# Output projection and final norm over 400 and 144 tokens in place of 272 and 272

**Trace summary.** The page is one execution under the profiler, slowest core; times in us unless marked ns, Lnnn a source line. Parts: engine busy times, 40 slices in busy tenths (PEclk is TensorE's granted clock), DMA queues, the critical chain, the costliest instruction groups (busy, mean ns, idle before and its releaser), DMA issues.

```text
span 595.9 us, 10872 instructions
## 1 busy us (share of the span) xinstructions
PE 540.7 (91%) x4060; PEld 494.8 (83%) x4060; DVE 425.6 (71%) x837; ACT 305.3 (51%) x732; POOL 304.1 (51%) x281
## 2 busy tenths in 40 slices
PE   0899999999896799889999998899999999899992
PEld 0899999999856799888999997687778778579992
DVE  4889998999998967897578021756876877873144
ACT  6766265385476874655335325355445355537220
POOL 4778778898899750774629731101300301416034
PEclk9899999999999799999999999999999999999997
DMA  7423223223305310350224232030030040121003
GB/s 253 127 71 109 76 74 96 83 56 94 91 1 145 118 52 2 105 149 11 55 88 125 87 88 60 6 86 19 2 91 19 0 127 20 53 54 54 1 30 122
DMA packets 31397, 43.17 MB, mean 72 GB/s; under 512 B 5840, under 2 KB 21744, under 8 KB 31344
## 3 DMA queue, kind: packets, MB, share of 16 engines
q1 hardware_dynamic: 31344, 42.47, 24.3%
HBM read 37.25 MB, written 3.10 MB: 68 GB/s over the span
## 4 chain that ended last, share of the span: by engine, by line
PE 56%; DVE 22%; POOL 7%; issue 7%; ACT 4%; SPq 3%; DMA 2%; POOLq 0%; DVEq 0%; ACTq 0%
PE ps L462 14%; PE ps L464 13%; PE ps L463 13%; DVE ps L1029 8%; POOL part L1386 4%; PE ps L1754 4%; PE ps L1795 3%; PE ps L1775 3%; ACT probs L866 1%; DVE probs L1280 1%; POOL rtop_lo L453 1%; DVE ps L956 1%; POOL rlow_lo L453 1%; DVE rowmax L1253 1%; SPq L518 1%
## 5 line engine op out<-in xcount | busy, mean ns | idle before, releaser
L453 POOL TENSOR_TENSOR rlow_lo<-stage,rlow_hi 128x384 fp32r<-128x384 f32 (+2 forms) x88 | 97.8, 1128 | 194.8 <-ACT rlow_hi L447 194.7
L462 PE MATMUL ps<-act_hi,rlow_hi 128*128 128x272 f32 (+1 forms) x368 | 110.1, 299 | 14.1 <-issue 6.6
L1029 DVE SCALAR_TENSOR_TENSOR ps<-v,vecs,ps 128x574 f32<-128x574 f32 x162 | 118.3, 812 | 0.0
L462 PE MATMUL ps<-act_hi,rtop_hi 128*128 128x272 f32 x384 | 111.9, 291 | 3.0 <-DVE v L1000 1.7
L464 PE MATMUL ps<-act_hi,rtop_lo 128*128 128x272 f32 x384 | 111.1, 289 | 0.0
L463 PE MATMUL ps<-act_lo,rtop_hi 128*128 128x272 f32 x384 | 110.5, 288 | 0.0
L464 PE MATMUL ps<-act_hi,rlow_lo 128*128 128x272 f32 (+1 forms) x368 | 108.3, 294 | 0.0
L463 PE MATMUL ps<-act_lo,rlow_hi 128*128 128x272 f32 (+1 forms) x368 | 108.2, 294 | 0.0
L462 PEld LDWEIGHTS ps<-act_hi,rlow_hi 128*128 128x128 f32 (+1 forms) x368 | 70.7, 192 | 16.4 <-issue 8.8
L462 PEld LDWEIGHTS ps<-act_hi,rtop_hi 128*128 128x128 f32 x384 | 72.2, 188 | 4.0 <-POOL rtop_lo L453 2.0
L453 POOL TENSOR_TENSOR rtop_lo<-stage,rtop_hi 128x384 fp32r<-128x384 f32 (+1 forms) x56 | 64.1, 1169 | 22.1 <-ACT rtop_hi L447 22.1
(11 more groups left out here) (191 smaller groups left out, 1223.6 us busy)
## 6 DMA issues: line engine op xcount, KB each, us to landing
stage<-w_in SPq DMA_DIRECT2D x64, 192.0 KB, 2.6
stage<-w_bi SPq DMA_DIRECT2D x24, 256.0 KB, 2.7
stage<-w_ao SPq DMA_DIRECT2D x16, 256.0 KB, 3.1
stage<-w_bo SPq DMA_DIRECT2D x16, 256.0 KB, 2.7
stage<-w_qb SPq DMA_DIRECT2D x16, 192.0 KB, 2.6
xT<-x_t SPq DMA_DIRECT2D x4, 544.0 KB, 5.4
y_out<-xT SPq DMA_DIRECT2D x16, 136.0 KB, 1.8
stage<-w_kb SPq DMA_DIRECT2D x8, 256.0 KB, 2.6
```

Of the source, the lines that this page charges most:

```text
L453: nc.gpsimd.tensor_tensor(l, stage[:, u % STAGES, 0:unit_cols(u)], h.bitcast(F32), ALU.subtract).then_inc(lo_done, 1)
L462: nc.tensor.matmul(out, wh, xh, start=start, stop=False)
L1029: ins = nc.vector.scalar_tensor_tensor(out=dst, in0=src, scalar=tap, in1=dst, op0=ALU.mult, op1=ALU.add)
```

**Starting point.**

| what | us |
|---|---|
| time, median of 3 runs | 596.04 (595.51 to 597.89) |
| span of the profiled execution | 595.9 |
| TensorE busy | 540.7 (91%) |
| VectorE busy | 425.6 (71%) |
| ScalarE, GpSimd busy | 305.3, 304.1 (51% each) |
| first half: 1/rms (one reciprocal takes 1.85), then GpSimd begins | 576.19 |
| second half: GpSimd begins | 588.41 |

**Reference program.**

```python
def rmsnorm(x, g):
    xf = x.astype(jnp.float32)
    y = xf * lax.rsqrt(jnp.mean(xf * xf, axis=-1, keepdims=True) + NORM_EPS)
    return (y * g.astype(jnp.float32)).astype(x.dtype)

def mla_mixer(u, pos, c, kr, k_pos, blocked, w_b_in, g_q_a, w_q_b, w_kv_b, w_b_out):
    ...
    o = o.reshape(B, T, N_HEADS * V_HEAD)
    return (o * jax.nn.silu(z)) @ w_b_out

# in trunk, per layer
    h = h + rmsnorm(out, g_post[layer])
```

**Change tried.** The boundary between the two halves moves from token 272 to token 400, in the output projection and everything behind it. The earlier stages keep 272 and 272. The number of instructions stays; half 0 has 400 columns in each, half 1 has 144. The buffer of the squares is laid out flat, so that the parts can differ in length.

```diff
--- before.py
+++ after.py
@@ -160,6 +160,9 @@
 assert not any(STEP_TASKS[F_EARLY_AT:])
 
 
+FINAL_TOKENS = ((0, 400), (400, T))
+
+
 def f_bank(n):
 
     return (6, 7)[n] if n < 2 else n % 4
@@ -293,7 +296,7 @@
         right.close()
         left.close()
 
-        right, (fsq,) = region("right", ("fsq", [P, NB, 6, HB], F32))
+        right, (fsq,) = region("right", ("fsq", [P, 6 * T], F32))
         right.close()
 
         left, (o_hi, btop_hi, o_lo, btop_lo) = region(
@@ -361,6 +364,17 @@
 
         def blk(b):
             return slice(b * HB, (b + 1) * HB)
+
+        def fblk(b):
+            return slice(*FINAL_TOKENS[b])
+
+        def flen(b):
+            return FINAL_TOKENS[b][1] - FINAL_TOKENS[b][0]
+
+        def fsquares(b, i, n=1):
+            first = 6 * FINAL_TOKENS[b][0] + flen(b) * i
+            got = fsq[:, first:first + n * flen(b)]
+            return got if n == 1 else got.rearrange("p (i t) -> p i t", i=n)
 
         def pair(b0):
 
@@ -535,7 +549,7 @@
                     sp.wait_ge(y_done, final_count(FINAL_DVE, b, m))
                 else:
                     sp.wait_ge(y_done_pool, final_count(FINAL_POOL, b, m))
-                sp.dma_start(y_out[:, m, blk(b)], xT[:, m, blk(b)]).then_inc(outs_done, 16)
+                sp.dma_start(y_out[:, m, fblk(b)], xT[:, m, fblk(b)]).then_inc(outs_done, 16)
             sp.wait_ge(outs_done, 16 * (1 + 2 * KD))
             sp.wait_ge(c_stored, 16)
             sp.wait_ge(conv_out_done, 32 * KD)
@@ -887,23 +901,23 @@
                     act.wait_ge(att_done, O_EARLY_DONE)
                     act.wait_ge(scores_done, 2 * O_EARLY_DONE)
                 for k in O_EARLY_AT.get(i, ()):
-                    nc.scalar.activation(o_hi[:, k, blk(0)], zs[:, k, blk(0)], ACT.Copy).then_inc(oe_hi, 1)
+                    nc.scalar.activation(o_hi[:, k, fblk(0)], zs[:, k, fblk(0)], ACT.Copy).then_inc(oe_hi, 1)
                 for u in AHEAD.get(i, ()):
                     hi(act, U_G + u)
 
 
             def oo_split(n):
                 b, k = O_LATE[n]
-                nc.scalar.activation(o_hi[:, k, blk(b)], zs[:, k, blk(b)], ACT.Copy).then_inc(oo_hi, 1)
+                nc.scalar.activation(o_hi[:, k, fblk(b)], zs[:, k, fblk(b)], ACT.Copy).then_inc(oo_hi, 1)
 
             def evac_f(n):
                 m, b = FTASKS[n]
                 act.wait_ge(f_done, n + 1)
                 if m >= 6:
                     act.wait_ge(fsum_done, 1 + b)
-                nc.scalar.activation(fsq[:, b, m if m < 6 else m - 4, :], ps[:, f_bank(n), 0:HB], ACT.Square).then_inc(fsq_done, 1)
+                nc.scalar.activation(fsquares(b, m if m < 6 else m - 4), ps[:, f_bank(n), 0:flen(b)], ACT.Square).then_inc(fsq_done, 1)
                 if n < F_EVACS:
-                    nc.scalar.activation(zs[:, m, blk(b)], ps[:, f_bank(n), 0:HB], ACT.Copy,
+                    nc.scalar.activation(zs[:, m, fblk(b)], ps[:, f_bank(n), 0:flen(b)], ACT.Copy,
                                          scale=vecs[:, V_POST1 + m:V_POST1 + m + 1]).then_inc(f_evac, 1)
 
             act.wait_ge(att_done, NITEM)
@@ -1314,14 +1328,14 @@
 
             for n, (b, k) in enumerate(O_LATE):
                 dve.wait_ge(oo_hi, n + 1)
-                nc.vector.tensor_tensor(o_lo[:, k, blk(b)], zs[:, k, blk(b)], o_hi[:, k, blk(b)].bitcast(F32),
+                nc.vector.tensor_tensor(o_lo[:, k, fblk(b)], zs[:, k, fblk(b)], o_hi[:, k, fblk(b)].bitcast(F32),
                                         ALU.subtract).then_inc(oo_lo, 1)
 
             for b, more, count in ((0, 2, 4), (1, 2, 8), (0, 4, 10), (0, 2, 12)):
-                fold(fsq[:, b, 0:2, :], fsq[:, b, more:more + 2, :], fsq_done, count, fsum_done, {10: 1, 12: 3}.get(count, 0))
+                fold(fsquares(b, 0, 2), fsquares(b, more, 2), fsq_done, count, fsum_done, {10: 1, 12: 3}.get(count, 0))
             for b in range(NB):
                 dve.wait_ge(fstat_done, b + 1)
-                variance(N_F + b, ps[:, 4 + b, 0:HB], D, b)
+                variance(N_F + b, ps[:, 4 + b, 0:flen(b)], D, b)
                 inverse(N_F + b, rstd_b, b)
 
 
@@ -1331,17 +1345,17 @@
                 def scale(i, b=b, tiles=tiles):
 
                     m = tiles[i]
-                    rstd = rstd_b[:, blk(b)]
+                    rstd = rstd_b[:, fblk(b)]
                     if b and m >= 4:
                         dve.wait_ge(fsq_done, 2 * KD)
-                        out = ps[:, m - 4, 0:HB]
+                        out = ps[:, m - 4, 0:flen(b)]
                         return out, link(nc.vector.scalar_tensor_tensor(
                             out=out, in0=out, scalar=vecs[:, V_POST1 + m:V_POST1 + m + 1], in1=rstd,
                             op0=ALU.mult, op1=ALU.mult))
-                    out = ps[:, 6 + i % 2, 0:HB]
+                    out = ps[:, 6 + i % 2, 0:flen(b)]
                     if i >= 2 and not b:
                         dve.wait_ge(y_done, i - 1)
-                    return out, link(nc.vector.tensor_tensor(out, zs[:, m, blk(b)], rstd, ALU.mult))
+                    return out, link(nc.vector.tensor_tensor(out, zs[:, m, fblk(b)], rstd, ALU.mult))
 
                 following = scale(0)
                 for i, m in enumerate(tiles):
@@ -1349,7 +1363,7 @@
                     if i + 1 < len(tiles):
                         following = scale(i + 1)
                     dve.wait_ge(dve_self, at)
-                    nc.vector.tensor_tensor(xT[:, m, blk(b)], part_of, xT[:, m, blk(b)], ALU.add).then_inc(y_done, 1)
+                    nc.vector.tensor_tensor(xT[:, m, fblk(b)], part_of, xT[:, m, fblk(b)], ALU.add).then_inc(y_done, 1)
 
 
         @block.gpsimd
@@ -1515,15 +1529,15 @@
                 tiles = FINAL_POOL[b]
                 base = len(FINAL_POOL[0]) * b
                 for i, m in enumerate(tiles):
-                    nc.gpsimd.tensor_tensor(zs[:, m, blk(b)], zs[:, m, blk(b)], rstd_b[:, blk(b)],
+                    nc.gpsimd.tensor_tensor(zs[:, m, fblk(b)], zs[:, m, fblk(b)], rstd_b[:, fblk(b)],
                                             ALU.mult).then_inc(pool_self, 1)
                     if i:
                         before = tiles[i - 1]
                         pool.wait_ge(pool_self, base + i)
-                        nc.gpsimd.tensor_tensor(xT[:, before, blk(b)], xT[:, before, blk(b)], zs[:, before, blk(b)],
+                        nc.gpsimd.tensor_tensor(xT[:, before, fblk(b)], xT[:, before, fblk(b)], zs[:, before, fblk(b)],
                                                 ALU.add).then_inc(y_done_pool, 1)
                 pool.wait_ge(pool_self, base + len(tiles))
-                nc.gpsimd.tensor_tensor(xT[:, tiles[-1], blk(b)], xT[:, tiles[-1], blk(b)], zs[:, tiles[-1], blk(b)],
+                nc.gpsimd.tensor_tensor(xT[:, tiles[-1], fblk(b)], xT[:, tiles[-1], fblk(b)], zs[:, tiles[-1], fblk(b)],
                                         ALU.add).then_inc(y_done_pool, 1)
 
 
@@ -1811,8 +1825,8 @@
                 for k in kts:
                     if n in FSTAT_SLOTS and k == KD // 2:
                         fstat1(FSTAT_SLOTS[n])
-                    last = mm3(ps[:, f_bank(n), 0:HB], cols(slot(U_BO + 8 * (m // 4) + k), P * (m % 4)), o_hi[:, k, blk(b)],
-                               o_lo[:, k, blk(b)], k == 0, k == KD - 1)
+                    last = mm3(ps[:, f_bank(n), 0:flen(b)], cols(slot(U_BO + 8 * (m // 4) + k), P * (m % 4)), o_hi[:, k, fblk(b)],
+                               o_lo[:, k, fblk(b)], k == 0, k == KD - 1)
                 return last
 
             def early(k):
@@ -1845,7 +1859,7 @@
 
                 pe.wait_ge(fsum_done, 4)
                 for i in range(2):
-                    last = nc.tensor.matmul(ps[:, 4, 0:HB], ones[:], fsq[:, 0, i, :], start=i == 0, stop=i == 1)
+                    last = nc.tensor.matmul(ps[:, 4, 0:flen(0)], ones[:], fsquares(0, i), start=i == 0, stop=i == 1)
                 last.then_inc(fstat_done, 1)
 
             def fstat1(slots, last=False):
@@ -1855,7 +1869,7 @@
                         pe.wait_ge(fsum_done, 2)
                     else:
                         pe.wait_ge(fsq_done, {4: 13, 5: 14, 2: 15, 3: 16}[i])
-                    ins = nc.tensor.matmul(ps[:, 5, 0:HB], ones[:], fsq[:, 1, i, :], start=i == 0, stop=last)
+                    ins = nc.tensor.matmul(ps[:, 5, 0:flen(1)], ones[:], fsquares(1, i), start=i == 0, stop=last)
                 return ins
 
             pe.wait_ge(att_done, NITEM - 1)
...
```

More of the change, by code:

```diff
@@ L558, in sqrt_of @@
             def sqrt_of(n, b=None):
-                s = slice(0, T) if b is None else blk(b)
+                s = slice(0, T) if b is None else blk(b) if n < N_F else fblk(b)
                 act.wait_ge(var_done, n + 1)
@@ L1507, in _ @@
                 for k in O_EARLY_AT.get({U_BO + 4: 30, U_BO + 5: 31}.get(u), ()):
-                    rest(zs[:, k, blk(0)], o_hi[:, k, blk(0)], o_lo[:, k, blk(0)], k + 1, oe_lo, oe_hi)
```

(1 more changed line is left out.)

**Predicted.** TensorE was taken to bound the kernel where the change acts. Its +8.8 us and longer statistics delay the first half's norm, GpSimd then sets the end: +6.1 us, rounded down a little, to 601.5 us, range 597 to 609.

**Outcome.** The kernel now needs 1.1% more time.

The kernel took 603.49 us (median of 4, 602.90 to 604.30) against 595.98 before (median of 4); the ratio is 1.0114, 95% interval 1.0097 to 1.0132. The forecast was 601.5 us, slower.

A forecast was written before the change was run, and what follows sets the result against it.

The forecast's parts named there:

- a spacing of 0.115 us: Output projection, second half: loading 128 weight columns takes about 0.115 us and cannot hide behind 144 columns.
- The sum on TensorE: Output projection: 192 products each at 0.181 and 0.115 us instead of 384 at 0.125, +8.8 us.
- The path: Kernel end: the second half waits for GpSimd, not TensorE's sum; end at 599.1 against 592.95, +6.1 us.
- the first half's product with ones: First half's statistics: they come 8.8 us later, after all eight of its products and five of the second half.
- the statistics: First half, before its final norm: at 400 columns they take about 1.8 us more.
- four tiles: GpSimd's final norm of the first half: about 9.8 us with 400 columns instead of 6.7, until 596.6.
- the last three: GpSimd's second-half norm: three tiles of 144 columns take 2.5 us instead of 4.5.
- about 0.7 falls into gaps of the attention: Early output projection: about 0.7 of TensorE's extra 8.8 us is absorbed by gaps in the attention.
- a 144-column product at 0.07 us: Output projection: weight load overlaps better, first half ends 5.4 us earlier, time about 596.5; no separate chance given.
- one at the rate of plain float32: Output projection: float32r with few columns falls to plain float32's rate, 0.245 us, time near 624; no separate chance given.

**Why the forecast was right, and 2 us short.**

The change makes the two halves of the tokens 400 and 144 in the output projection and the final norm. It cost 7.5 us by the medians (595.98 to 603.49); the forecast said 5.5, in its range of 597 to 609.

**Main cause, shown: a product of 144 columns does not come faster than one every 0.111 us, and that floor comes with its 128 weight columns.** The forecast gave it a spacing of 0.115 us, from loads of 128 and 32 columns that last 195 and 109 ns; measured are 0.111. (The same step from the loads of 128 and 64 columns in one kernel, 188 and 135 ns, gives 0.106.) If time went by columns it would be near 0.07. Three runs settle it. With 64 weight columns in these products the spacing fell to 0.067 and the kernel to 598.79 us, 4.7 less. (The output is narrower by half there too; that the load sets the floor, and not the output, is argued from the loads' durations, 188 and 135 ns, and not shown apart.) With halves of 304 and 240, the products of 240 columns also came 0.110 us apart, which is what streaming them takes, and the kernel was level with before (ratio 1.0001, 0.9989 to 1.0014). With 64 columns in the second half the spacing was again 0.111 while the clock was full. The Trainium skill ("TensorE: Matmul & The Clock Gate", section "LDWEIGHTS (loading the stationary operand)") gives a weight load as the number of weight columns over 1.2, in ns, 107 for 128; at full clock the trace agrees, with 4 ns more between starts, and at the granted clock of 0.50 the measured spacing was 0.213 us, twice that.

**The sum on TensorE, right.** Forecast 8.8 us, from spacings of 0.181 and 0.115; measured 192 x (0.183 + 0.111) - 384 x 0.125 = 8.4.

**The path, right: it leaves TensorE earlier.** The forecast said that GpSimd, not TensorE, would end last, since the first half's norm starts later and is longer. So it was. Its work began 9.3 us later than before (585.46 against 576.19; forecast 10.6): the first half's product with ones came 8.1 us later and not 8.8, and the statistics grew by 1.2 us and not 1.8. It took 9.4 us over four tiles (forecast 9.8) and 2.8 on the last three (forecast 2.5), and ended 4.7 us later, not 6.1. Norming only 272 of the first half's 400 columns took the kernel to 600.93 us, and GpSimd then waited for TensorE's end. With 64 weight columns as well the kernel came slightly under the one before (ratio 0.9978, 0.9965 to 0.9991), with no such wait. So about 4.7 us of the cost hang on the weight load and the rest mostly on the longer work behind it; the load matters because it moves the start of that work.

**The 2.3 us between spans and medians: most of them lie ahead of the change.** The granted clock falls for some 3 us at a few places of the kernel, in some executions and not in others. Near 370 us, in a stage that the change does not touch, it fell in the profiled execution of before and not in that of after; near 520 us it fell in both. TensorE had idled 2.2 us before 370 and 1.9 to 2.2 us before 520 in both, so the idle time alone does not decide. Up to 370 us the two traces run together (the first score products of the attention start at 370.2 and 370.1 us), behind the fall they do not (the same attention products start at 418.0 and 416.5). The first instruction that the change widens, the first early split of the attention's output, starts 1.55 us later in the trace of before. Before, the split and the stretch with the granted clock (third figure from the end):

```profile
512.75 0.74 ACT L890 ACTIVATE o_hi<-zs 128x272 fp32r<-128x272 f32 x2
370.00:376.00 6.00, 5.46 (x27) 5.18 (x27) 2.91 (x10) 2.03 (x7) 1.28 (x1) 0.72 0.00 0
```

and after:

```profile
511.20 0.96 ACT L904 ACTIVATE o_hi<-zs 128x400 fp32r<-128x400 f32 x2
370.00:376.00 6.00, 5.61 (x36) 5.09 (x37) 4.28 (x14) 2.62 (x10) 1.28 (x1) 1.00 0.01 3
```

Counted from that split, the cost is 6.75 us and not 5.2, and it can be set beside the forecast term by term:

| stretch | before | after | grew by | forecast |
|---|---|---|---|---|
| first early split to the first product behind the attention | 22.79 | 24.59 | +1.80 | +0.6 |
| to the first half's product with ones | 36.35 | 44.17 | +7.82 | +8.2 |
| to GpSimd's start on the first half | 4.30 | 5.50 | +1.20 | +1.8 |
| GpSimd's start to its last result | 16.76 | 12.16 | -4.60 | -4.5 |
| last result to the end of the span | 2.95 | 3.48 | +0.53 | 0 |
| sum | 83.15 | 89.90 | +6.75 | +6.1, rounded to 5.5 |

**The term that was too small: "about 0.7 falls into gaps of the attention".** The forecast let half of the early products' extra time vanish and charged 0.6 us for this stretch; it grew by 1.8. Three more profiled kernels with 400-column early work and a fall of the clock near 520 us took 24.50, 24.58 and 24.59 us for it. The 24 early products should grow by 1.4 us in all, and 1.05 of them show between the instructions around them, so only a quarter was absorbed. Another 0.5 us the forecast did not have at all: the splits of the first half became wider too, and their two pairs start 4.98 us apart before and 5.52 after. Narrowing the early products alone gave 602.63 us, ratio 1.0107 beside 1.0114, too close to tell, so the sizes are read from the traces. The last store's 0.5 us was not in the forecast either. Against these 1.7 us stand 1.1 that it had too much, on TensorE, in the statistics and on GpSimd, so the total came out closer than its parts; that much is luck.

**What stays open.** 0.75 us lie between 6.75 and the 7.5 of the medians. The 47 executions of the kernel before on record come in two groups, 595.3 to 596.2 (26 of them) and 596.6 to 598.2 us, while only four exist after the change. Six profiled kernels have early splits of 400 or 480 columns, and the clock fell near 520 us in five of them; of the two with 272 and 304 columns, it fell in one. Whether the wider splits make the fall more frequent is not shown.

The two rivals of the forecast, a 144-column product at 0.07 us (596.5 us in all) and one at the rate of plain float32, 0.245 us (624 us in all), are both ruled out by the spacing of 0.111.

**What to carry to other kernels.**

When a matmul's moving side is split unevenly, compare each part with the weight load in front of it: here 128 float32r weight columns cost 0.111 us at full clock, so a split is free on TensorE as long as the smaller part needs at least that to stream (240 columns), and 144 columns, which stream in 0.067, throw away four tenths of their slot. Then follow what waits for the larger part; a part that finishes later and is longer can hand the end of the kernel to an engine that was idle before. And before you subtract two spans, count from the last instruction that the change leaves alone: here that turned 5.2 us into 6.75.

**What the runs showed that was not expected.**

With halves of 480 and 64 TensorE's records show it busy for all of 553 to 560 us, yet its granted clock fell from 1.00 to 0.50 (2.4 to 1.2 GHz) at about 558.3, amid products of 64 columns that had begun at 553.8, and was back only at about 575, some 5 us into products of 480 columns. In that state these products came 0.213 us apart instead of 0.111, so the floor of the weight load follows the clock; the first 480-column products after them came 0.40 us apart instead of 0.22. Some 55 of the thin and 12 of the wide products lost 55 x 0.102 + 12 x 0.18 = 7.8 us in this stretch, of the 12 by which the kernel (621.03 us) lies above the 609 expected from its columns and loads. The granted clock fell again near 603 us, amid the second batch of 64-column products; what that cost was not taken apart. With 144 columns at the same spacing of 0.111 us it stayed at 1.00 from 540 to 585 us. Each of these is one execution, so how often thin products bring the fall is not shown.
